# The first experts' inputs picked by matmul from rows in SBUF, an input projection by Strassen's identity, and six weight pieces requested together

### Which function is being tuned?

```python
def second_block(x, ...):
    ...
        u = _rmsnorm(h, norm1_w[l])
        proj = u @ w_in[l]
        gq, gk, gv, gg, glf, glb, aq, ak, av = jnp.split(proj, split_at, axis=-1)
        ...
        moe = _hier_moe(u.reshape(B * S, D), router_group_w[l], ...)
...
def _hier_moe(h, wg, bg, we, be, w_gate, w_up, w_down):
    ...
    def expert_block(args):
        xblk, eid = args
        return (jax.nn.silu(xblk @ w_gate[eid]) * (xblk @ w_up[eid])) @ w_down[eid]

    yb = lax.map(expert_block, (xb, block_expert)).reshape(cap, D)
    y_s = yb[dest] * w_s[:, None].astype(h.dtype)
    return jnp.zeros((T, D), h.dtype).at[tok_s].add(y_s)
```

### Which lines change?

- `route` keeps all four 128-token row blocks in SBUF (two of them in the buffer that gathers use later) and ScalarE no longer waits for a store before it takes the next. The matmuls that gave the first slots' token numbers are gone. TensorE multiplies the kept rows with the masks (`pick_inputs`), which gives the first expert's inputs (pair 0 of the second layer) already transposed in PSUM. Pair 1 of the second layer is picked in the next block, between the products of expert 1 and `down(0)`. The first gathers, their transposes and the wait at the end of `route` for the stored rows are gone; GpSimd lists the tokens first and waits for the stores then.
- In the first layer six pieces of weights are requested once the experts are ranked, not two.
- The input projection is computed by Strassen's identity over halves of the contraction, of the columns and of the tokens, in the same order of products as the feed-forward layer: 56 matmuls of 256 columns for each piece. VectorE makes the sums of weights and tokens and combines the products; ScalarE takes copies and scales the token-major results; GpSimd adds the squares; the weights have two buffers, not three. The narrow products alternate between their two column groups.

```diff
--- before.py
+++ after.py
...
+    def keeps_rows(self, first_two, last_two, picks):
+        self.rows = [first_two[:, 0, :], first_two[:, 1, :], last_two[:, 0, :], last_two[:, 1, :]]
+        self.holds, self.picked, self.pick_banks = picks
...
+def pick_inputs(k, r, pe, part, pair):
+
+    bank, lo, hi = r.pick_banks[part]
+    both = r.token_rows[0] < r.B
+    width = 2 * r.token_rows[0] if both else r.token_rows[0]
+    for c in range(lo, hi):
+        for q in range(NT):
+            which = r.holds[:, :, q, :] if both else r.holds[:, pair, q, :]
+            mm = pe.matmul(k.ps[:, bank, (c - lo) * width:(c - lo + 1) * width], r.rows[q][:, c * P:(c + 1) * P], which,
+                           start=q == 0, stop=q == NT - 1)
+    return mm
+
+
+def wait_for_rows(k, pool):
+
+    for j in range(2):
+        pool.wait_ge(k.stored[j].sem, k.stored[j].at(0))
...
-        row = sb("row", [P, 2, D], stack=s)
         place, place_b = sb("place", [P, NT, 4], stack=s), sb("place_b", [P, NT, 4], stack=s)
-        holds = sb("holds", [P, 2, NT, R], stack=s)
-        token = sb("token", [P, NT], stack=s)
+        holds = r.holds
...
+                turn_rows(3)
...
-                turn_rows(3)
-                pe.wait_ge(k.v_for_t.sem, k.v_for_t.at(3))
-                for a in range(2):
-                    for q in range(NT):
-                        mm = pe.matmul(k.ps[0:R, 0, 256 + a:257 + a], holds[:, a, q, :], token[:, q:q + 1],
-                                       start=q == 0, stop=q == NT - 1)
-                mm.then_inc(k.prod_v.sem, 1)
-
                 pe.wait_ge(k.v_for_t.sem, k.v_for_t.at(4))
                 pe.matmul(k.ps[:, 3, 0:E], over[:, :], k.square("earlier")[0:E, 0:E], start=True, stop=True)
                 pe.matmul(k.ps[0:E, 2, P:P + OVER], k.square("le")[0:E, 0:E], over[:, 0:OVER], start=True,
                           stop=True).then_inc(k.prod_v.sem, 1)
+
+                pe.wait_ge(k.a_for_v.sem, k.a_for_v.at(NT))
+                for part in range(len(r.pick_banks)):
+                    pick_inputs(k, r, pe, part, 0).then_inc(r.picked, 1)
...
-                    if q >= 2:
-                        act.wait_ge(k.stored[q % 2].sem, k.stored[q % 2].at(16))
...
-                for j in range(2):
-                    act.wait_ge(k.stored[j].sem, k.stored[j].at(32))
...
-                dve.tensor_copy(slot_token[:, 0:2], k.ps[0:R, 0, 256:258])
-                dve.drain().then_inc(k.v_for_p.sem, 1)
...
-            @block.gpsimd
-            def _(pool):
-                for j in range(2):
-                    pool.wait_ge(k.stored[j].sem, k.stored[j].at(32))
-                pool.wait_ge(k.v_for_p.sem, k.v_for_p.at(2))
...
+            last_rows, holds = sb("last_rows", [P, 2, D], stack=blocks), sb("holds", [P, 2, NT, P], stack=blocks)
+            x_turned = sem("x_turned")
+            r.keeps_rows(xg, last_rows, (holds, x_turned, ((4, 0, 4), (5, 4, 8))))
...
-            xt = sb("xt", [P, 2, KC, P], stack=blocks)
+            xt = h[:, 0:4, :].rearrange("p (a b) n -> p a (b n)", a=2).rearrange("p a (c n) -> p a c n", c=KC)
...
-                    gather_pair(pool, 0)
-                    gather_pair(pool, 1)
                     list_tokens(k, r, pool)
+                    wait_for_rows(k, pool)
...
-                        pool.wait_ge(x_turned, q - 1)
+                        pool.wait_ge(x_turned, PICKED + max(1, q - 2))
...
-                    turn_pair(0)
-                    turn_pair(1)
                     hidden(0)
                     for e in range(E):
                         if e + 1 < E:
                             hidden(e + 1)
+                        if e == 0:
+                            for part in range(PICKED):
+                                mm = pick_inputs(k, r, pe, part, 1)
+                            mm.then_inc(x_turned, 1)
...
-    HB, EARLY = 64, 2
+    HB, EARLY = 64, 6
...
+            last_rows, holds = sb("last_rows", [P, 2, D], stack=blocks), sb("holds", [P, 2, NT, T], stack=blocks)
+            x_ps = sem("x_ps")
+            r.keeps_rows(xg, last_rows, (holds, x_ps, tuple((bank, *n) for bank, n in zip((4, 5, 0), ROUNDS))))
...
-                    gather_block(pool, 0)
                     list_tokens(k, r, pool)
+                    wait_for_rows(k, pool)
...
-                    for n in range(3):
-                        x_rounds(0, n)
...
-        wb = k.sb("in_wb", [P, 3, KC, 512], stack=s)
+        wb = k.sb("in_wb", [P, 2, KC, 512], stack=s)
+        tok = k.sb("in_tok", [P, 4, KH, HT], stack=s)
+        col = k.sb("in_col", [P, 2, KH, HT], stack=s)
+        cc = k.sb("in_cc", [P, 4, 512], stack=s)
...
+                for n in range(2, N):
+                    sp.wait_ge(seven.p3_ps.sem, seven.p3_ps.at(n - 1))
                     load(sp, n)
...
+                def product(n, r, left, right, start):
+                    for q in range(2):
+                        for c in range(KH):
+                            w, x = left(q, c), right[:, c, :]
+                            if not is_fm(n):
+                                w, x = x[:, q * P:(q + 1) * P], w
+                            mm = pe.matmul(region(n, r)[:, q * HT:(q + 1) * HT], w, x,
+                                           start=start and q == 0 and c == 0, stop=c == KH - 1, skip_group_check=True)
+                    return mm
...
-                for n, (kind, _, _) in enumerate(pieces):
-                    pe.wait_ge(k.landed[n % 3].sem, k.landed[n % 3].at(16 * (n // 3 + 1)))
-                    for g in range(4):
-                        e = 4 * n + g
-                        pe.wait_ge(k.v_for_t.sem, k.v_for_t.at(e - 5))
-                        for c in range(KC):
-                            if e == 0:
-                                pe.wait_ge(u_made, c + 1)
-                            own, tokens = wb[:, n % 3, c, :], u[:, c, :]
-                            piece = slice(g * P, (g + 1) * P)
-                            mm = pe.matmul(k.ps[:, e % 6, :], own[:, piece] if kind == "fm" else tokens[:, piece],
-                                           tokens if kind == "fm" else own, start=c == 0, stop=c == KC - 1)
-                        mm.then_inc(k.prod_a.sem, 1)
-                        if e == SUMS_AFTER:
-                            pe.wait_ge(squares_added, 1)
-                            pe.matmul(k.ps[:, 7, :], k.square("ones"), norm.sqr[:, 0, :], start=True, stop=True).then_inc(
-                                rms_sums, 1)
-                        if e == TURN_AFTER:
-                            pe.wait_ge(rms_ready, 1)
-                            for q in range(NT):
-                                mm = pe.matmul(k.ps[:, 7, q:q + 1], rms[:, q * P:(q + 1) * P], k.square("ident")[:, 0:1],
-                                               start=True, stop=True)
-                            mm.then_inc(rms_turned, 1)
+                for n in range(N):
+                    pe.wait_ge(k.landed[n % 2].sem, k.landed[n % 2].at(16 * (n // 2 + 1)))
+                    if n >= 2:
+                        pe.wait_ge(seven.upper_left.sem, seven.upper_left.at(n - 1))
+                    if n == 0:
+                        pe.wait_ge(u_made, KH)
+                    product(n, 0, raw(n, 0, 0), tokens(0, 0), True).then_inc(seven.p1_ps.sem, 1)
+                    if n == 0:
+                        pe.wait_ge(seven.tokens_first.sem, seven.tokens_first.at(1))
+                    pe.wait_ge(seven.weights_summed.sem, seven.weights_summed.at(n + 1))
+                    if n >= 2:
+                        pe.wait_ge(seven.lower_left.sem, seven.lower_left.at(n - 1))
+                    product(n, 1, summed(n, 1), t2, True).then_inc(seven.p6_ps.sem, 1)
+                    if n >= 2:
+                        pe.wait_ge(seven.upper_right.sem, seven.upper_right.at(n - 1))
+                    product(n, 2, summed(n, 0), t1, True)
+                    if n == 0:
+                        pe.wait_ge(seven.tokens_summed.sem, seven.tokens_summed.at(1))
+                    pe.wait_ge(seven.u2_made.sem, seven.u2_made.at(n + 1))
+                    product(n, 1, raw(n, 1, 0), t3, False).then_inc(seven.p7_ps.sem, 1)
+                    pe.wait_ge(seven.p1_taken.sem, seven.p1_taken.at(n + 1))
+                    product(n, 0, raw(n, 0, 1), tokens(1, 0), False).then_inc(seven.p2_ps.sem, 1)
+                    if n == 0:
+                        pe.wait_ge(squares_added, 1)
+                        pe.matmul(k.ps[:, 7, :], k.square("ones"), norm.sqr[:, 0, :], start=True, stop=True).then_inc(
+                            rms_sums, 1)
+                    pe.wait_ge(seven.lower_right.sem, seven.lower_right.at(n + 1))
+                    product(n, 1, raw(n, 1, 1), t4, False).then_inc(seven.p4_ps.sem, 1)
+                    pe.wait_ge(seven.last_weights.sem, seven.last_weights.at(n + 1))
+                    product(n, 2, raw(n, 0, 1), tokens(1, 1), False).then_inc(seven.p3_ps.sem, 1)
```

(146 more changed lines are left out.)

94 lines of the change are left out of this document (47 added, 47 removed).

### Where does the old version spend its time?

How to read it: one execution, slowest core, us unless ns; L and a number is a source line. 1 busy time by engine, 2 the same in 40 slices (tenths; PEclk the granted TensorE clock), 3 DMA queues, 4 the chain that set the end, 5 groups by cost and what they waited for, 6 DMA issues and landing times. The chain is left out here.

```text
span 3183.8 us, 58027 instructions
## 1 busy us (share of the span) xinstructions
PE 2694.9 (85%) x25633; PEld 1854.2 (58%) x25633; DVE 1207.3 (38%) x1890; ACT 629.8 (20%) x1171; POOL 181.9 (6%) x186
## 2 busy tenths in 40 slices
PE   6998778788688999995699999996997887877785
PEld 2544667677435888442589879883434644444443
DVE  4573467777454444617201111105117641101013
ACT  0110455455312001002200010002005610000001
POOL 0110111111100000000100000000000001000000
PEclk8999688999999999996799999997998988999997
DMA  8553222221402544900799997504201048999995
GB/s 320 173 166 99 69 58 59 59 59 32 154 28 75 186 142 130 372 17 15 205 357 323 350 360 289 198 26 142 79 1 73 1 174 346 426 427 425 428 426 200
DMA packets 246134, 594.65 MB, mean 187 GB/s; under 512 B 24780, under 2 KB 135918, under 8 KB 231160
## 3 DMA queue, kind: packets, MB, share of 16 engines
q1 hardware_dynamic: 213272, 482.43, 41.4%
q0 software_dynamic: 17824, 51.97, 5.0%
q10 hardware_dynamic: 14784, 56.47, 4.5%
HBM read 543.97 MB, written 46.83 MB: 186 GB/s over the span
## 5 line engine op out<-in xcount | busy, mean ns | idle before, releaser
L2959 PE MATMUL ps<-hier_wb,hier_xt 128*64 128x256 f32 x2048 | 245.3, 396 | 73.2 <-DMA hier_wb<-in_expert_w_up 42.3
L3358 PE MATMUL ps<-moe_xt,moe_wb 128*128 128x152 f32 (+2 forms) x2112 | 302.7, 306 | 4.4 <-DMA moe_wb<-in_moe_w 2.6
L3358 PEld LDWEIGHTS ps<-moe_xt,moe_wb 128*128 128x128 f32 x2112 | 291.4, 192 | 16.9 <-issue 3.9
L2959 PEld LDWEIGHTS ps<-hier_wb,hier_xt 128*64 128x64 f32 x2048 | 162.2, 143 | 167.6 <-issue 64.5
L1939 PE MATMUL ps<-ffn_h,ffn_wb 128*128 128x256 f32 x704 | 157.4, 382 | 9.1 <-ACT ffn_h L1619 9.1
L2095 PE MATMUL ps<-ffn_g,ffn_wd 128*128 128x512 f32 x352 | 155.2, 604 | 4.5 <-PEq L1907 4.5
L1939 PEld LDWEIGHTS ps<-ffn_h,ffn_wb 128*128 128x128 f32 x704 | 135.0, 192 | 28.4 <-issue 9.9
L2975 PE MATMUL ps<-hier_wb,hier_actT 128*64 128x512 f32 x512 | 120.3, 613 | 17.6 <-DMA hier_wb<-in_expert_w_down 10.7
L2095 PEld LDWEIGHTS ps<-ffn_g,ffn_wd 128*128 128x128 f32 x352 | 67.9, 193 | 90.6 <-issue 90.6
L3639 DVE SCALAR_TENSOR_TENSOR moe_th<-moe_th,ps 128x152 f32<-128x152 f32 (+2 forms) x75 | 25.1, 335 | 250.7 <-ACT moe_th L3516 250.7
L3784 PE MATMUL ps<-in_u,in_wb 128*128 128x512 f32 x256 | 111.9, 599 | 5.9 <-ACT in_u L3809 5.9
(11 more groups left out here) (580 smaller groups left out, 4230.2 us busy)
## 6 DMA issues: line engine op xcount, KB each, us to landing
moe_wb<-in_moe_w SPq DMA_DIRECT2D x54, 2048.0 KB, 12.7
hier_wb<-in_expert_w_gate SPq DMA_DIRECT2D x32, 2048.0 KB, 37.2
hier_wb<-in_expert_w_up SPq DMA_DIRECT2D x32, 2048.0 KB, 37.3
hier_wb<-in_expert_w_down SPq DMA_DIRECT2D x32, 2048.0 KB, 38.4
moe_wb<-in_moe_w SPq DMA_DIRECT2D x27, 1536.0 KB, 9.9
ada_late<-in_ada_w ACTq DMA_DIRECT2D x8, 3072.0 KB, 12.6
ffn_wb<-in_ffn_w SPq DMA_DIRECT2D x22, 1024.0 KB, 8.3
ada_rest<-in_ada_w POOLq DMA_DIRECT2D x64, 256.0 KB, 3.4
```

The source lines that it names most:

```text
L2959: mm = pe.matmul(k.ps[both_halves(a), bank, 0:256], xs[:, c, :], wb[:, slot, at:at + 256], start=c == 0, stop=c == KC - 1)
L3358: mm = pe.matmul(k.ps[:, bank, 0:width], wb[:, slot, at:at + P], xs[:, c, 0:width], start=c == 0, stop=c == KC - 1)
```

### How long did it take before?

| | |
|---|---|
| median of 3 runs | 3182.36 us (3182.34 to 3190.82) |
| the profiled execution | 3185.61 us, span 3183.8 us |
| TensorE matmul busy | 2694.9 us (85% of the span) |
| VectorE, ScalarE, GpSimd busy | 1207.3, 629.8, 181.9 us |
| moved by DMA | 594.65 MB, mean 187 GB/s |
| mean granted TensorE clock | 0.925 of full speed |

### What was expected?

TensorE was taken to bound the input projection and DMA at 426 GB/s the second experts; savings of 18 (projection), 12 (first routing) and 12 us (second) sum to 42 us. Predicted 3140 us, range 3127 to 3155.

### What happened to the run time?

Change in run time: -0.97%.

| | kernel before | kernel after |
|---|---|---|
| median | 3186.03 us (6 runs, 3177.5 to 3191.14) | 3154.8 us (6 runs, 3146.36 to 3166.23) |
| ratio | | 0.9903 (0.9879 to 0.9928) |
| profiled execution, span | 3183.8 us | 3144.2 us |
| TensorE matmul busy | 2694.9 us | 2660.1 us |
| VectorE, ScalarE, GpSimd busy | 1207.3, 629.8, 181.9 us | 1253.4, 642.5, 187.1 us |

The kernel became 31 us faster by the medians. The ratio compares the changed kernel with executions of the kernel before that ran beside it, and the interval is one of 95%. A second set of five runs of the changed kernel gave 0.9893 (0.9874 to 0.9911).

What follows compares the result with a forecast made beforehand.

Steps and rivals of the forecast that it cites:

- the input projection: Norm and projection, bound by TensorE: shorter pieces save 20 us, narrow products 5.5, less a later start and squares; net 18 us.
- the first routing: First layer's routing: picks, block change and three copies replace gather and transposes, so the first expert starts earlier; 12 us saved.
- the second routing: Ahead of the DMA-bound second experts: first weight piece released near 2640 instead of 2652.6 us, returning 12 us.
- the strongest way to become slower: Input projection: VectorE's adds pace pieces at over 36 us; with picks at half clock, near 3195 us; slower 0.02.
- The later start: Input projection: the first product waits for four chunks and the first sum of weights, costing about 4 us.
- The 3 us set aside for squares added on GpSimd: Input projection: the squares now added by GpSimd may cost 3 us.
- the pause in the stream of weights: Second experts: after eight prefetched pieces the stream moves 135 GB/s for 20 us, a hole of 13.7 us.
- less than feared: Second routing: picks of about 11 us at a partly low clock, products starting near 2637 instead of 2647.5 us.
- start near 1551 us: First routing: after 8.8 us of picks, block change and three copies, the first expert starts there instead of at 1562.9.
- only keep this from being lost: First routing: the other four weight pieces, asked for earlier, merely protect the 12 us saved; no separate gain claimed.
- the start at a low clock: First routing: the slow-clocked start of the first expert is gone too, counted within the 12 us saved.
- two landed pieces: First routing: the first two weight pieces have landed by the time the first expert starts near 1551 us.

### Why was the prediction wrong in the first layer and held in the two other places?

The forecast was 42 us less: 18 from the input projection, 12 from the first routing, 12 from the second. The medians gave 31 us less (ratio 0.9903, 0.9879 to 0.9928), and the stretches of two traces 34.8 us less each. The direction held. The measured median, 3154.8 us, lies at the very edge of the range that was given (3127 to 3155 us). The sum was too large, and one term of it, the first routing, carries the miss: 8 to 9 us of the 11 us that are lacking.

**The main cause of the gain** is the input projection with 17.1 us and the second routing with 13.9 us, by the stretches of the traces before and after. **The main cause of the shortfall**: the first layer, forecast to give 12 us, gave 3.8. SyncE was busy with four further requests for weights until 1556.9 us, and the stage could not end before it. Behind this lies a second cause. With four requests in place of six the start came 8.2 us earlier, but the lists of tokens that GpSimd writes then held up the weights, and 6.5 us went again.

**The input projection (forecast 18, measured 17.1 and 18.7 in two traces).** TensorE paced it, before and after. The period of a piece fell from 27.5 to 24.17 us, what the feed-forward layer's period of 24.18 us had promised; VectorE, whose chain of adds was named as the strongest way to become slower, was busy for 40 of the 100 us from 2240 to 2340 us and held nothing up there. (The price of that rival does not follow from its own figures: six pieces at 36 us in place of 27.5 us are 51 us more, which with the other gains comes to about 3204 us and not 3195.) With the old projection put back into the changed kernel the stretch was 15.6 us longer (17.2 against the second trace) and no other changed stretch moved. The narrow products with 16 columns, alternated between two column groups, took 7.05 us for 12.21: 0.22 us a record where it was 0.38, and where a record of 512 columns over the whole array takes 0.43. So two of them run side by side. The Trainium skill, "TensorEngine Tiling (Array Packing)", Key Properties, says that different tiles of the array can load weights and multiply in parallel; the trace agrees, with these 0.22 us. The later start cost 3.9 us (9.8 us of waiting where it was 5.9; 8.1 in the second trace), as allowed for. The 3 us set aside for squares added on GpSimd were not needed for that, since TensorE did not wait for them, but a wait of 3.7 us for VectorE's first combined block, which the forecast did not have, stood in their place. That the term came out so near is in part luck.

**The second routing (forecast 12, measured 13.9 and 13.3).** The stretch of the 32 experts is bound by DMA (425 to 428 GB/s in each full 80 us of it, before and after), and the forecast was that only the pause in the stream of weights counts. The 32 experts and the end took 536.3 us before and 536.4 after, so all that the start won reached the end. The pause, 20 us at 135 GB/s, became 20 us at 367 GB/s, with the DMA engines busy all the time. Before, 17.7 us passed between the routing's last work on VectorE and the first product: the wait for the stored rows, the gather, transposes and copies. After, it was 1.6 us. The picks (8.9 us) cost less than feared. Even so the routing up to VectorE's last work became only 2.2 us longer (41.5 us where it was 39.3), so the rest of it became shorter by some 6.7 us, which the forecast did not have: ScalarE no longer waited 8.5 and 4.2 us for stores.

**The first routing (forecast 12, measured 3.8 and 2.8): the step that failed.** It was said that the first expert would start near 1551 us, and that asking for four more pieces would "only keep this from being lost". The picks ended at 1548.4 us, near the plan, though they took 10.5 us and not 8.8: the first 16 of their 64 records ran at the lower granted clock. But the first product started at 1558.97. Two things stood in the way, and the forecast had neither.

- *Six requests hold the barrier.* Of SyncE's six requests (four for 2 MB, two for 1.5 MB) the first two took 0.4 and 0.5 us, the next four 3.4, 6.0, 3.8 and 7.3 us, and the sixth ended at 1556.9 us. The stage ends with a barrier of all engines, and the next began at 1557.3. With four requests, and with two, the start came 8.1 to 8.2 us earlier. And the kernel before with six requests as its only change became slower, 3201.15 us and a ratio of 1.004 (1.0022 to 1.0058), with its first product 15.1 us later. So requesting six pieces was a loss in itself in the kernel before, and in the changed kernel it held the start back by 8 us, which the picks covered up.
- *An earlier start is paid for in waits for weights.* With four requests the first expert started 8.2 us earlier, but the eight experts took 6.5 us longer, as TensorE waited 7.3 us for weights and not 1.7. With two requests they took 16.9 us longer. Where four pieces were requested and the token lists of this layer (the eight scatters of token numbers that GpSimd issues) were left out, the experts took 457.3 us and not 464.6, at the same early start: the lists hold up the weights. The layer would then have saved 13.2 us, the size that was forecast, in a kernel that lacks work it needs. Four requests in place of six alone brought 1.7 us by the two stretches (519.0 us for 520.7), and both together 9.4 us (511.3). The lists alone, with six requests, were not left out in any run; TensorE waited only 1.7 us for weights there.

The forecast also counted the start at a low clock as gone. It was shorter, not gone: in the first 15 us of products the mean granted clock was 0.82 of full speed before and 0.88 after. TensorE had idled 18.2 us before, up to the transposes, and then ran the first 5.4 us of products at the lower of its two levels (1.2 GHz); after, it had idled 10.4 us, and ran 3.5 us so. With four requests it idled 2.2 us and the clock was 1.00. With the lists left out as well it was 0.89 after the same 2.2 us, so the idle time just ahead does not settle it alone.

The wrong inference was to read two landed pieces as enough. In the kernel before, TensorE waited 18.2 us for the gathered rows, and in that time four more requests of SyncE began (1542.4 to 1555.4 us) and all eight scatters of the lists were issued (1546.1 to 1556.0 us). As the gather goes, they show.

With four requests and the lists, the DMA engines were 95 and 101% busy in the two halves of the 30 us after the start and moved 217 and 233 GB/s; without the lists it was 289 and 380. The Trainium skill, "DMA: Bandwidth & Descriptors", Specifications, puts the smallest transfer for full rate at 512 B, and each list entry is one 4-byte number. The rate is lower with the lists, but the trace does not show this rule as the reason: the lists' own packets took 5.2 us of the 16 engines' added time in the changed kernel, and it was the packets of the weights that took longer (those of 1536 bytes about 100 ns, and 75 ns without the lists). How the lists slow them stays open.

Left open: how much of the 13.9 us of the second routing is due to the picks and how much to the rows kept in SBUF; neither was undone in a run, so this gain is shown by the traces alone. It stood at 43.1 to 43.7 us in three traces with the change, and at 57.0 without. The whole kernel with the old projection was 10 to 13 us slower than the changed one by ratios, 15.6 by its stretch, and the intervals are too wide to tell these apart.

### What carries over to other kernels?

A transfer request takes time of the engine that makes it. If that engine takes part in a barrier, request only as many pieces ahead as it can place before the other engines are done; here that was four of six. When a wait is removed ahead of a stage that streams weights, list everything that ran under that wait, requests and small transfers included, and ask where it will run now. And ask when the later pieces land, not only the first. Where the stage is bound by DMA from its start to its end, as in the second layer here, what shortens the pause in the stream reached the end in full.

### What did the runs show of the hardware?

- A request is not free once requests pile up. Of requests of 1.5 to 2 MB on one queue, the first two took 0.4 and 0.5 us, the third 3.4 and the sixth 7.3. In other runs a sixth request took 13.17 us (two requested early, beside the token lists), 18.43 (the kernel before, beside the lists) and 10.78 (without them). The Trainium skill, "DMA: Bandwidth & Descriptors", Issuing engines are not separate DMA queues, calls the sequencer's time to initiate a DMA "usually small relative to the DMA itself". The first two requests agree; the sixth took 7.3 of the 24.7 us from its start to its landing, and there the measurement decides.
- The second layer's requests, also of 2 MB but 16 KB in one run for each partition, took 0.42 to 0.58 us each, eight in a row. The first layer's requests move 2 KB or 1.5 KB in one run, eight for each partition. That the number of runs in a request makes the difference fits, but no run varied it alone.
- Eight indirect DMAs that move 4 KB in all (128 numbers of 4 bytes each) cost 7.3 us in the stretch of the eight experts: 464.6 us with them, 457.3 without, at the same start.
- Two narrow products, each in a column group of its own, ran in 7.05 us when they alternated and in 12.21 us one after the other, with the same 32 records.
